# Embedding products moved into the stages that add expert results, their gate weights loaded a stage earlier, and x's read-back waited for where it is first used

## The diff under test

Each of the two add stages loads p and ple_w of one layer (1 MB each), makes the 8 embedding products between its transposes, squares them with a running sum per token into a small table that is kept, copies them to SBUF on ScalarE and stores them to DRAM (4 MB). layer_embedding reads them back, and multiplies by the norm's gains as it weighs. The stage before it loads gate weights in place of p, ple_w and the gains: half of them (2 MB) for le0, all 4 MB for le1.

In the expert stage, the last step's up product is moved behind the down product of the step before; the conditional loads of the last down weights are issued ahead of x's read-back, and the read-back is waited for on VectorE in the add stage.

```diff
-class EarlyEmbedding:
+class EmbeddingProducts:
+    def __init__(self, pT, ple_w, ple_norm, ple_gate, rows, ss):
+        self.pT, self.w, self.norm, self.gate, self.rows, self.ss = pT, ple_w, ple_norm, ple_gate, rows, ss
+class EarlyGate:
+    def __init__(self, s, products, chunks):
+        self.chunks, self.w = chunks, products.gate.rearrange("(k p) f -> p k f", p=P)[:, 0:chunks]
+        self.got = s.sb("g", [P, chunks, products.gate.shape[1]])
+        self.loaded = s.sem("g_loaded")
     def load(self, sp):
-        pT, w, norm = self.sources
-        sp.dma_start(self.nrm[:], norm.rearrange("(a d) -> a d", a=1).to_broadcast([P, norm.shape[0]])).then_inc(self.loaded, 16)
+        sp.dma_start(self.got[:], self.w).then_inc(self.loaded, 16)
...
-def add_and_norm(nc, name, x_tm, place, y_rows, alpha, xT, ident, by_row):
+def add_and_norm(nc, name, x_tm, place, y_rows, alpha, xT, ident, by_row, x_back, emb):
...
+        KP = emb.pT.shape[0] // P
+        p, w = s.sb("p", [P, KP, NT * P]), s.sb("w", [P, KP, D])
+        raw = s.sb("raw", [P, 2, D])
+        sq = s.sb("sq", [P, D])
+        ep = s.ps("ep", [P, 2, D])
+        p_loaded, es, squares, raws, turns = (s.sem(n) for n in ("p_loaded", "es", "squares", "raws", "turns"))
+        raw_stored = [s.sem(f"raw_stored{c}") for c in range(2)]
         with s.block() as block:
             @block.sync
             def _(sp):
+                sp.dma_start(p[:], emb.pT.rearrange("(k p) t -> p k t", p=P)).then_inc(p_loaded, 16)
+                sp.dma_start(w[:], emb.w.rearrange("(k p) f -> p k f", p=P)).then_inc(p_loaded, 16)
                 sp.dma_start(gains[:], by_row).then_inc(gains_loaded, 16)
+                for n in range(NT):
+                    sp.wait_ge(raws, n + 1)
+                    sp.sem_inc(turns, 1)
+                    sp.dma_start(emb.rows[n * P:(n + 1) * P], raw[:, n % 2, :]).then_inc(raw_stored[n % 2], 16)
+                for c in range(2):
+                    sp.wait_ge(raw_stored[c], 16 * (NT // 2))
             def _(dve):
                 link = Chain(dve, chain)
                 link(dve.memset(eps[:], 1e-5))
+                dve.wait_ge(x_back, 16)
...
             @block.scalar
             def _(act):
+                def keep_product(n):
+                    act.wait_ge(es, n + 1)
+                    act.wait_ge(squares, n)
+                    act.activation(sq[:], ep[:, n % 2, :], ACT.Square, accum_out=emb.ss[:, n:n + 1]).then_inc(squares, 1)
+                    if n >= 2:
+                        act.wait_ge(raw_stored[n % 2], 16 * (n // 2))
+                    act.activation(raw[:, n % 2, :], ep[:, n % 2, :], ACT.Copy).then_inc(raws, 1)
                 act.wait_ge(gains_loaded, 16)
                 for n in range(NT + 1):
...
                         row.then_inc(kept, 1)
+                        keep_product(m)
+                act.wait_ge(squares, NT)
             @block.tensor
             def _(pe):
+                def product(n):
+                    if n >= 2:
+                        pe.wait_ge(raws, n - 1)
+                        pe.wait_ge(squares, n - 1)
+                    for h in range(H):
+                        for k in range(KP):
+                            mm = pe.matmul(ep[:, n % 2, h * BANK:(h + 1) * BANK], p[:, k, n * P:(n + 1) * P],
+                                           w[:, k, h * BANK:(h + 1) * BANK], start=(k == 0), stop=(k == KP - 1))
+                    mm.then_inc(es, 1)
+                pe.wait_ge(p_loaded, 32)
+                product(0)
+                product(1)
                 for n in range(NT):
                     pe.wait_ge(centred, n + 1)
                     pe.wait_ge(kept, max(n - 1, 0))
                     for k in range(KD):
                         tr = pe.transpose(tp[:, n % 2, k, :], x_tm[:, n, k * P:(k + 1) * P], ident[:])
                     tr.then_inc(turned, 1)
+                    if n + 2 < NT:
+                        product(n + 2)
...
                 even = coming(TURNS - 1, None, 0)
                 next_in(TURNS - 1, None, 0, even)
                 next_down(TURNS - 2, None, 1, coming(TURNS - 2, None, 1))
+                next_down(TURNS - 1, None, 0, even)
                 sp.wait_ge(gates, 2 * TURNS)
                 sp.dma_start(x_tm[:], x_rows.rearrange("(n p) d -> p n d", p=P)).then_inc(x_back, 16)
-                next_down(TURNS - 1, None, 0, even)
-                sp.wait_ge(x_back, 16)
...
-                        hide(first, i, c)
+                        hide(first, i, c, slice(0, 2 if more else 1))
                         for part in range(2):
                             if more:
                                 turn_x(*following, part)
                             if c == 1 or first > 0:
                                 down(*before, part)
+                        if not more:
+                            hide(first, i, c, slice(1, 2))
                         turn_hidden(first, i, c)
...
-def layer_embedding(nc, name, xT, x_tm, early, ple_gate, ident, out=None, room=None):
+def layer_embedding(nc, name, xT, x_tm, emb, early, ident, out=None, room=None):
...
+        assert early.chunks in (KD // 2, KD)
+        rest = s.sb("g", [P, KD - early.chunks, D]) if early.chunks < KD else None
+        nrm = s.sb("nrm", [P, D])
-        ss = s.sb("ss", [P, NT])
+        ss = emb.ss
         eps = s.sb("eps", [P, 1])
-        both = TokenPairs(s, xT, g[:, 0:KD // 2, :], g[:, KD // 2:KD, :], room)
+        both = TokenPairs(s, xT, early.got[:, 0:KD // 2, :], early.got[:, KD // 2:KD, :] if rest is None else rest[:], room)
...
             def _(sp):
-                sp.dma_start(g[:], ple_gate.rearrange("(k p) f -> p k f", p=P)).then_inc(g_loaded, 16)
+                if rest is not None:
+                    sp.dma_start(rest[:], emb.gate.rearrange("(k p) f -> p k f", p=P)[:, early.chunks:]).then_inc(rest_loaded, 16)
+                sp.dma_start(nrm[:], emb.norm.rearrange("(a d) -> a d", a=1).to_broadcast([P, D])).then_inc(nrm_loaded, 16)
+                for u in range(both.units):
+                    sp.dma_start(e[:, 2 * u:2 * u + 2, :], emb.rows.rearrange("(n p) d -> p n d", p=P)[:, 2 * u:2 * u + 2]).then_inc(e_loaded[u], 16)
...
             @block.tensor
             def _(pe):
-                pe.wait_ge(loaded, 48)
-                for n in range(NT):
-                    if n >= 2:
-                        pe.wait_ge(kept, n - 1)
-                        pe.wait_ge(squares, n - 1)
-                    for h in range(H):
-                        for k in range(KP):
-                            mm = pe.matmul(ep[:, n % 2, h * BANK:(h + 1) * BANK], p[:, k, n * P:(n + 1) * P],
-                                           w[:, k, h * BANK:(h + 1) * BANK], start=(k == 0), stop=(k == KP - 1))
-                    mm.then_inc(es, 1)
-                pe.wait_ge(g_loaded, 16)
+                pe.wait_ge(early.loaded, 16)
                 for u in range(both.units):
                     for which in range(7):
+                        if u == 0 and rest is not None and which == both.P2:
+                            pe.wait_ge(rest_loaded, 16)
                         both.multiply(pe, u, which)
...
             @block.scalar
             def _(act):
-                for n in range(NT):
-                    act.wait_ge(es, n + 1)
-                    act.wait_ge(squares, n)
-                    act.activation(sq[:], ep[:, n % 2, :], ACT.Square, accum_out=ss[:, n:n + 1]).then_inc(squares, 1)
                 act.wait_ge(consts, 1)
-                act.wait_ge(squares, NT)
                 act.activation(ss[:], ss[:], ACT.Sqrt, bias=eps[:, 0:1], scale=1.0 / D).then_inc(roots, 1)
...
             def _(dve):
                 link = Chain(dve, chain)
                 dve.memset(eps[:], 1e-6).then_inc(consts, 1)
-                dve.wait_ge(loaded, 48)
-                for n in range(NT):
-                    dve.wait_ge(squares, n + 1)
-                    dve.tensor_tensor(e[:, n, :], ep[:, n % 2, :], nrm[:], ALU.mult).then_inc(kept, 1)
-                dve.wait_ge(g_loaded, 16)
+                dve.wait_ge(early.loaded, 16)
+                if rest is not None:
+                    dve.wait_ge(rest_loaded, 16)
                 both.sum_columns(dve)
                 dve.wait_ge(roots, 1)
                 link(dve.reciprocal(ss[:], ss[:]))
-                dve.wait_ge(kept, NT)
+                dve.wait_ge(nrm_loaded, 16)
                 def weigh(i):
                     u, j = pieces[i]
                     n, cut = 2 * u + j // 2, slice(j % 2 * BANK, (j % 2 + 1) * BANK)
+                    if j == 0:
+                        dve.wait_ge(e_loaded[u], 16)
+                    if j % 2 == 0:
+                        link(dve.tensor_tensor(e[:, n, :], e[:, n, :], nrm[:], ALU.mult))
                     dve.wait_ge(sigs, i + 1)
...
```

(80 more changed lines are left out.)

## The computation

```python
for i in range(2):                                  # first block
    x = layer_norm(ALPHA * x + mixed @ w_out[i], ln_g[i, 0], ln_b[i, 0])
    x = layer_norm(ALPHA * x + moe(x, ...), ln_g[i, 1], ln_b[i, 1])
...
for i in range(2):                                  # second block
    h = layer_norm_2(DEEPNORM_ALPHA * h + mix @ w_out[i], ln_g[i], ln_b[i])
    e = rms_norm(p[i] @ ple_w[i], ple_norm[i])      # p[i]: 1024 x 256, ple_w[i]: 256 x 1024
    h = h + jax.nn.sigmoid(h @ ple_gate[i]) * e     # ple_gate[i]: 1024 x 1024
```

## Where the time went without the edit

| what | us |
|---|---|
| median of 3 runs (5693.64 to 5703.66) | 5694.63 |
| the profiled execution, and its span | 5682.0, 5680.1 |
| TensorE busy | 4771.1 (84%) |
| VectorE, ScalarE, GpSimd busy | 2423.2, 1223.0, 746.2 |
| first add stage: first and last transpose start | 1303.9, 1337.4 |
| second add stage: first and last transpose start | 2678.4, 2711.6 |
| TensorE busy, 1310 to 1320 us (granted clock 0.50 of full) | 3.85 of 10 |
| VectorE and ScalarE busy, 1310 to 1320 us | 9.51, 6.16 |
| TensorE busy, 4156 to 4187 us (products of le0; clock 0.90) | 30.70 of 31 |
| DMA in that stretch: mean share of the 16 engines, GB/s | 0.35, 136 |

### Profiler output for the unedited kernel

How to read it: one execution, slowest core, us unless ns; L and a number is a source line. 1 busy time by engine, 2 the same in 40 slices (tenths; PEclk the granted TensorE clock), 3 DMA queues, 4 the chain that set the end, 5 groups by cost and what they waited for, 6 DMA issues and landing times. The chain is left out here.

```text
span 5680.1 us, 92719 instructions
## 1 busy us (share of the span) xinstructions
PE 4771.1 (84%) x37753; PEld 2459.7 (43%) x37753; DVE 2423.2 (43%) x3868; ACT 1223.0 (22%) x2329; POOL 746.2 (13%) x566
## 2 busy tenths in 40 slices
PE   7998869886978577996889979996699998967799
PEld 5554423223467332322434368886344443312243
DVE  2434620006146671002633857776644532533343
ACT  1223201002212310101422312222221114411112
POOL 0000100002310230001220000000422332201101
PEclk9999979997989788997989989998899999988899
DMA  4111285673344537675222343333302224668621
GB/s 156 50 52 53 85 297 209 229 274 112 126 118 134 209 120 267 244 268 206 80 97 71 119 110 79 85 78 115 149 30 78 74 85 164 213 233 270 224 85 60
DMA packets 571461, 810.28 MB, mean 143 GB/s; under 512 B 150688, under 2 KB 324256, under 8 KB 570600
## 3 DMA queue, kind: packets, MB, share of 16 engines
q1 hardware_dynamic: 506936, 638.54, 34.1%
q0 software_dynamic: 26464, 95.43, 4.8%
q10 hardware_dynamic: 37712, 71.35, 3.4%
HBM read 1366.67 MB, written 199.82 MB: 276 GB/s over the span
## 5 line engine op out<-in xcount | busy, mean ns | idle before, releaser
L158 PE MATMUL ri_acc<-xT,ri_w 128*128 128x512 f32 (+1 forms) x576 | 255.3, 602 | 11.4 <-DMA ri_w<-in_even_w_in 11.4
L646 PE MATMUL na_acc<-xT,na_w 128*128 128x512 f32 x448 | 215.4, 628 | 14.7 <-ACT na_q L714 7.0
L158 PEld LDWEIGHTS ri_acc<-xT,ri_w 128*128 128x128 f32 (+1 forms) x576 | 109.4, 191 | 157.1 <-issue 145.5
L778 DVE SCALAR_TENSOR_TENSOR na_e<-na_s,na_bs 128x256 f32<-128x256 f32 (+1 forms) x96 | 47.1, 491 | 291.4 <-PE na_t L672 253.1
L213 PE MATMUL hi_acc<-hi_T,hi_S 128*128 128x512 f32 x384 | 170.0, 592 | 0.0
L1885 DVE TENSOR_TENSOR moe0e_hy<-moe0e_hy,moe0e_u_ps 128x512 f32<-128x512 f32 x20 | 13.8, 688 | 352.4 <-ACT moe0e_hy L1851 352.4
L1802 PE MATMUL moe0e_y_ps<-moe0w_wd,moe0e_hT 128*32 128x512 f32 x640 | 149.5, 610 | 16.7 <-DMA moe0w_wd<-in_exp_w_down 14.6
L1802 PE MATMUL moe1e_y_ps<-moe1w_wd,moe1e_hT 128*32 128x512 f32 x640 | 149.4, 610 | 14.7 <-DMA moe1w_wd<-in_exp_w_down 9.7
L1781 PE MATMUL moe0e_u_ps<-moe0x_up,moe0e_xb 128*32 128x512 f32 x320 | 144.6, 606 | 17.5 <-issue 8.8
L1885 DVE TENSOR_TENSOR moe1e_hy<-moe1e_hy,moe1e_u_ps 128x512 f32<-128x512 f32 x20 | 13.8, 688 | 340.9 <-ACT moe1e_hy L1851 327.8
L1781 PE MATMUL moe1e_g_ps<-x_tm,moe1e_xb 128*32 128x512 f32 x640 | 145.7, 609 | 7.9 <-DMA xT<-in_exp_w_gate 7.2
(11 more groups left out here) (866 smaller groups left out, 10344.8 us busy)
## 6 DMA issues: line engine op xcount, KB each, us to landing
x_tm<-in_exp_w_gate SPq DMA_DIRECT2D x80, 2048.0 KB
xT<-in_exp_w_gate SPq DMA_DIRECT2D x80, 2048.0 KB
moe1w_wu<-in_exp_w_up SPq DMA_DIRECT2D x80, 2048.0 KB
moe0w_wu<-in_exp_w_up SPq DMA_DIRECT2D x60, 2048.0 KB
moe0w_wd<-in_exp_w_down SPq DMA_DIRECT2D x40, 2048.0 KB
moe0e_wd<-in_exp_w_down SPq DMA_DIRECT2D x40, 2048.0 KB
moe1w_wd<-in_exp_w_down SPq DMA_DIRECT2D x40, 2048.0 KB
moe1e_wd<-in_exp_w_down SPq DMA_DIRECT2D x40, 2048.0 KB
```

What stands on the lines that cost most here:

```text
L158: mm = pe.matmul(self.acc[i % 2][0:n, h * BANK:(h + 1) * BANK], self.wbuf[i % 3][:, k, 0:n], self.rhs[:, k, h * BANK:(h + 1) * BANK], star ...
L646: mm = pe.matmul(acc[:, h * BANK:(h + 1) * BANK], wt[:, u, :], xT[:, u, h * BANK:(h + 1) * BANK], start=(u == 0), stop=(u == KD - 1))
L778: link(dve.scalar_tensor_tensor(out=e[:, b, live], in0=sp_[:, b, live], scalar=SCALE, in1=bss[j % 2][:, block, table, skipped * KC:(skippe ...
```

## Expected

TensorE was taken to pace both layer_embedding stages and VectorE both add stages. From 5695 us, 82 saved and 122 added in the add stages gave about 5735 us, range 5700 to 5770, with slower at 0.75.

## Measured

The edit cost 0.94% of the run time.

The change made the kernel slower: 5751.14 us (median, 5750.51 to 5755.49) against 5699.15 us for the kernel before on the same chip; the ratio is 1.0094, 95% interval 1.008 to 1.0107. The profiled execution has a span of 5748.7 us (run time 5750.51 us).

The account below looks back on a forecast made before the run.

Parts of the forecast that it names:

- the main cause: In the add stages, the new work forms a ring of waits between TensorE and ScalarE, so nothing overlaps.
- the cost of the add stages: Each of two add stages grows by 45 to 75 us, taken as 61; twice that is 122 us.
- the savings: 29 us in the last embedding stage, 27 in the first, 13 in each expert stage; together about 82 us off.
- The ring's size: In the add stages, a turn costs 10.6 to 14.8 us, where tiles followed every 4.8 us; six such turns per stage.
- its terms as written (6, 3.8 to 7, 1.9): Per turn: ScalarE about 6 us with root and handovers, TensorE's product 3.8 to near 7, transposes 1.9.
- The eight scalings of a tile: ScalarE's eight scalings in one turn of an add stage take about 3.3 us.
- The part of the slow clock: In the add stages, idle gaps of 6 us should keep TensorE's clock low for part of each turn.
- The embedding stages: Embedding products of 30.4 us leave each layer_embedding stage: 29 us saved in the last, 27 in the first.
- this half arriving behind the first product: In the first embedding stage, the second half of the gate weights arrives behind the first product; 27 us credited there.
- The expert stage's end: In each expert stage the 12.0 us wait for the last down weights goes, with some slow clock: 13 us each.

Follow-up runs that it names:

- with the gaps closed: The changed kernel with ScalarE's square and copy of product n moved ahead of the scaling of tile n in both add stages; 5656.22 us, ratio 0.9925 to the kernel before.

## Afterwards

### Why the prediction was right, and where its terms were not

The forecast was 5735 us in a range of 5700 to 5770, slower; measured 5751. It was right on the main cause. That the sum came so close is in part luck: the cost of the add stages was put at 122 us and measured 97, the savings were put at 82 and measured 51, and the two errors largely cancelled.

**Main cause, as forecast.** In the two stages that add expert results, the new work closes a ring between TensorE and ScalarE. TensorE makes the embedding product of each of 8 token tiles between the transposes of the tiles, ScalarE copies it out and scales the transposed tile. Product n+2 waits for ScalarE's copy of product n (products have two buffers in PSUM, the memory that TensorE writes); ScalarE takes that copy behind the scaling of tile n; the scaling needs transposes n; and transposes n+1 stand behind product n+2 in TensorE's order. Every turn shows TensorE idle for 4.91 us on the copy, and products 10.9 to 12.5 us apart, where tiles followed each other every 4.8 us before. With the square and copy moved ahead of the scaling, and nothing else changed, the kernel took 5656.22 us: 52 us more than the kernel before became 37 less, so the order of two groups of ScalarE instructions cost some 90 us. The Trainium skill, "TensorE: Matmul & The Clock Gate", in the table at its head, states that ScalarE's queue is strictly first in, first out. The trace agrees: products 0 and 1 were done when TensorE turned to the transposes at 1308.5 us, and ScalarE stood idle for 1.74 us until it could scale at 1309.65; the square of product 0 started only at 1312.4, behind the scaling.

**The ring's size, a little too large.** The forecast put 10.6 to 14.8 us on a turn and 61 us on each stage; its terms as written (6, 3.8 to 7, 1.9) add up to 11.7 to 14.9. A turn took 11.6 us on average (1314.5 to 1372.6 in five): 4.9 of ScalarE for the forecast 6, a product of 5.1 to 6.7, and transposes of 1.0 for 1.9. The eight scalings of a tile took 2.9 us, as before the change (23.1 us for 8 tiles), where the forecast had 3.3. From the last scaling of expert results to ScalarE's last instruction the first add stage grew from 65.7 to 110.2 us and the second from 64.6 to 112.1, each with a store behind it that lands 2.7 us later (median). That is 47 and 50 us. The part of the slow clock was right. The granted clock over the turns was 0.80 in the first stage and 0.78 in the second, and 1.00 with the gaps closed. The six products after an idle gap took 34.2 and 35.7 us in all, and 22.1 with the gaps closed, so 12 to 14 us of each stage's loss is the lower clock after each wait.

**The embedding stages, a little too much.** Forecast 29 and 27 us saved; the traces show 25.9 and 20. In the last stage the slow start, which the products had absorbed, fell to the gate products (98.96 us for 96.17), and the gains multiplication lengthened the tail (12.8 us for 11.1). In the first stage the gate products began at a granted clock of 0.59 and waited 3.2 us for the half of the gate weights that is not loaded early; the forecast had this half arriving behind the first product.

**The expert stage's end, the step that failed.** The forecast credited 13 us to each of the two expert stages for the vanished wait on the last down weights, 12.0 us; in the second stage that wait had been 9.7. The expert stage's part alone, on the kernel before, took 5688.51 us against 5693.15, a ratio of 0.9989 with an interval that reaches 1. The wait of 12.0 us did go, but the store of result rows now ran beside the 4 MB read-back, and VectorE waited 11.6 us for it. With the read-back issued later, after that store, the wait on the store went, and the add stage's first gather came 22.5 us after the last scaling of expert results in place of 12.4: no gain either (5694.06 us). The forecast followed one wait and did not ask what the transfer moved out of its way would collide with next. The Trainium skill, "DMA: Bandwidth & Descriptors", section "Issuing engines are not separate DMA queues", states that transfers started by different engines run on the same 16 DMA engines and interleave. The trace agrees: the store from ScalarE's queue was waited for 11.6 us beside a read-back from SyncE's, and was not with the read-back issued after it.

**The sum as measured.** Add stages +47 and +50, embedding stages -20 and -26, the expert stages' ends together about -5 (by the run with that part alone): +46, beside the measured +52. The 6 us between are within the spread of the kernel before (5673.39 to 5705.38), and where they lie stays open.

**Traffic is not the cause.** With the products, squares and copies left out but every load, store and read-back of them kept, the kernel took 5662.62 us and the transposes of an add stage spanned 33.5 us, as before the change.

### What to carry to other kernels

When work is put into another engine's idle time, write down, for each engine, the order of the old and new instructions and follow the buffers around: idle time is free only if no ring of waits runs through both orders. Take the instruction that frees a buffer ahead of the one that needs the other engine's newest result; here that one move turned a loss of 52 us into a gain of 37. Before a transfer is moved out of the way of another, ask what it will run beside next: here the wait was not removed by two reorderings, and showed up at the next store each time.

### What the runs showed of the hardware beyond expectation

With the ring open, the added products kept TensorE's clock up for the work around them: the granted clock over the first add stage's tiles was 1.00, where it was 0.50 before the change, and a transpose took 273 ns at the median in place of 421. The stage as a whole did not get shorter by it: from the last scaling of expert results to ScalarE's last instruction it is 69.2 us in place of 65.7.

A store of result rows was slow by itself, and slower beside a 4 MB read. Each step stores two transfers of 256 KB. With the read-back issued later, the two issued from 1260.5 us ran alone: from 1263 to 1268 us they moved 88 GB/s and kept the 16 transfer engines busy for a mean share of 0.24, and they had landed when VectorE needed their buffers at 1268.5. With the expert stage's part alone, the read was issued at 1258.1 us, all 16 engines were busy at 406 GB/s from 1266 to 1275 us, and it took 20.3 us to land; of the two stores, the first, issued at 1265.6, was waited for until 1278.0 us and the second until 1280.7. From these shares the store uses about a quarter of the engines, as an estimate, and shares them with the read. Whether the expert stage would end sooner with the store spread over all of them was not tested.
